# Routed expert blocks scattered into two tables of token rows instead of one

**Profile.** One profiled execution on the slowest core, in us unless ns is written; L12 is line 12 of the kernel. 1 busy time (PEld: TensorE's weight loads), 2 busy tenths in 40 slices (PEclk: granted clock), 3 DMA queues, 4 the chain that ended last, 5 costly groups with the idle time before them and its releaser, 6 DMA issues. The chain is left out here.

```text
span 3564.4 us, 47063 instructions
## 1 busy us (share of the span) xinstructions
PE 3319.5 (93%) x18017; PEld 2823.4 (79%) x18017; DVE 2552.8 (72%) x3696; ACT 1822.4 (51%) x2490; POOL 1115.7 (31%) x665
## 2 busy tenths in 40 slices
PE   7999789799999999995997899999999999899999
PEld 4987568577877878784876677889999998688787
DVE  3453565878988989895344845569988886688786
ACT  3332542578887888886221344333348872233332
POOL 0000300267777787771000000001013334344341
PEclk9999999899999999997998999999999999999999
DMA  5353113477777777785211211236568889999996
GB/s 193 130 173 115 52 54 102 182 255 247 257 251 249 252 244 259 250 269 166 83 59 40 76 36 60 101 133 227 187 232 314 338 334 399 361 377 373 357 369 226
DMA packets 259679, 747.02 MB, mean 210 GB/s; under 512 B 52640, under 2 KB 112816, under 8 KB 225024
## 3 DMA queue, kind: packets, MB, share of 16 engines
q1 hardware_dynamic: 178224, 570.77, 44.2%
q0 software_dynamic: 81232, 173.25, 15.0%
HBM read 793.57 MB, written 110.65 MB: 254 GB/s over the span
## 5 line engine op out<-in xcount | busy, mean ns | idle before, releaser
L2022 DVE TENSOR_TENSOR w_lo<-w_raw,w_hi 128x2048 fp32r<-128x2048 f32 x285 | 652.3, 2289 | 103.5 <-ACT w_hi L1872 99.1
L1872 ACT ACTIVATE w_hi<-w_raw 128x2048 fp32r<-128x2048 f32 x288 | 551.5, 1915 | 29.3 <-DMA w_raw<-in_e_w,over_rows 25.2
L3061 POOL DMA_INDIRECT rows<-in_peer_u_rows,row_at x128 | 177.1, 1384 | 1230.9 <-DVE row_at L3237 805.5
L662 DVE TENSOR_TENSOR w_lo<-w,w_hi 128x1024 fp32r<-128x1024 f32 (+5 forms) x142 | 173.4, 1231 | 279.8 <-ACT w_hi L636 278.8
L1530 PE MATMUL ps_peer<-peer_xT_hi,w_hi 128*128 128x384 f32 x1024 | 352.8, 345 | 13.6 <-DVE w_lo L3152 13.5
L3152 DVE TENSOR_TENSOR w_lo<-w_raw,w_hi 128x2048 fp32r<-128x2048 f32 x128 | 293.0, 2289 | 98.5 <-ACT w_hi L3072 97.9
L2214 PE MATMUL ps_gu<-w_hi,h2T_hi 128*128 128x512 f32 x792 | 321.6, 406 | 26.7 <-DVE w_lo L2022 24.2
L1532 PE MATMUL ps_peer<-peer_xT_hi,w_lo 128*128 128x384 f32 x1024 | 343.5, 335 | 0.0
L1531 PE MATMUL ps_peer<-peer_xT_lo,w_hi 128*128 128x384 f32 x1024 | 343.5, 335 | 0.0
L636 ACT ACTIVATE w_hi<-w 128x1024 fp32r<-128x1024 f32 (+5 forms) x142 | 149.7, 1063 | 350.2 <-DMA w<-in_w_in 228.3
L1530 PE MATMUL ps_peer<-w_hi,coef_hi 128*128 128x512 f32 x768 | 301.6, 393 | 24.6 <-DVE w_lo L3152 22.5
(11 more groups left out here) (546 smaller groups left out, 8281.6 us busy)
## 6 DMA issues: line engine op xcount, KB each, us to landing
w_raw<-in_e_w SPq DMA_DIRECT2D x195, 1024.0 KB, 6.4
w_raw<-in_peer_u SPq DMA_DIRECT2D x64, 1024.0 KB, 6.0
w_raw<-in_peer_v SPq DMA_DIRECT2D x64, 1024.0 KB, 9.2
w<-in_w_in SPq DMA_DIRECT2D x60, 512.0 KB, 4.8
acts<-act_out SPq DMA_DIRECT2D x64, 384.0 KB, 6.6
gates<-gate_tile SPq DMA_DIRECT2D x6, 4096.0 KB, 17.1
gates_back<-gates SPq DMA_DIRECT2D x16, 1536.0 KB, 15.4
act_back<-acts SPq DMA_DIRECT2D x64, 384.0 KB, 10.7
```

Of the source, the lines that this page charges most:

```text
L1872: nc.scalar.activation(w_hi[:, slot(n), :], w_raw[:, slot(n), :], ACT.Copy).then_inc(hi_done.sem, 1)
L2022: nc.vector.tensor_tensor(w_lo[:, slot(n), :], w_raw[:, slot(n), :], w_hi[:, slot(n), :].bitcast(F32), ALU.subtract).then_inc(lo_done.sem, 1)
L3061: nc.gpsimd.indirect_dma_start(out=row(i), out_offset=None, in_=src, in_offset=bass.IndirectOffsetOnAxis(ap=row_at[:, which, k:k + 1], axi ...
```

**Starting point.**

| what | value |
| --- | --- |
| time, median of 3 runs | 3558.47 us (3551.72 to 3573.37) |
| time of the profiled execution | 3566.24 us |
| its span | 3564.4 us |
| PE busy | 3319.5 us, 93% |
| DVE busy | 2552.8 us, 72% |
| ACT busy | 1822.4 us, 51% |
| POOL busy | 1115.7 us, 31% |
| the 95 indirect scatters (line 1824) | 740.8 to 1645.1 us (first and last start), 219.5 us of POOL, landing after 7.8 us (median) |

**Task.**

```python
def moe_ffn(h, w_router, b_router, w_e_gate, w_e_up, w_e_down, w_sh_gate, w_sh_up, w_sh_down):
    ...
    def expert_block(acc, blk):
        tok, wt, e = blk
        yb = swiglu(h_pad[tok], w_e_gate[e], w_e_up[e], w_e_down[e]) * wt[:, None]
        return acc.at[tok].add(yb), None
    routed, _ = lax.scan(expert_block, jnp.zeros((n + 1, d), h.dtype), ...)
    return swiglu(h, w_sh_gate, w_sh_up, w_sh_down) + routed[:n]
...
    y = moe_ffn(h2, ...)
    return x + g_ffn * y.reshape(b, s, d)
```

**Modification.** There are two tables, `expert_rows_0` and `expert_rows_1`. The shared expert's blocks are stored in the first; the second is filled with zeros at the start of the stage, by four stores from an SBUF tile that GpSimd clears. Even routed blocks add into the first table and odd ones into the second, so that a scatter waits only for the scatter two blocks before it. At the end both tables are read back, and VectorE adds the two halves of a tile ahead of the multiplication by the gate row. The loads of `meta` now wait for the stores of the zeros (the zero tile lies over `meta`).

```diff
--- before.py
+++ after.py
@@ -1688,6 +1688,8 @@
     meta = core.sb("meta", [META, D], high=True)
     stat = core.sb("rows_stat", [P, 4, 2 * T + 1])
     rows = core.alias(h2, "token_rows", [P, T, D], F32)
+    odd_rows = core.alias(w_hi, "odd_rows", [P, T, D], F32)
+    zeros = core.alias(meta, "zero_rows", [P, D], F32)
     gate_row, final_row = core.alias(lists, "gate_row", [P, D], F32), core.alias(pick, "final_g", [P, D], F32)
     junk = core.alias(w_raw, "rows_junk", [P, D], F32)
     xn = keep["xn_2"] = core.alias(w_hi, "xn_2", [P, T + 1, D], F32)
@@ -1748,6 +1750,9 @@
         @block.sync
         def _(sp):
             keep_and_fetch(sp)
+            sp.wait_ge(wslot_clear.sem, wslot_clear.at(2))
+            for t in range(T):
+                sp.dma_start(scratch["expert_rows_1"][t * P:(t + 1) * P, :], zeros[:]).then_inc(rows_kept.sem, 16)
 
             def refill(sp, n):
                 w, part = units[n]
@@ -1768,6 +1773,7 @@
             sp.wait_ge(route_dve.sem, step["tables"])
             sp.dma_start(gate_row[:], scratch["gate_rows"][1].partition_broadcast(P)).then_inc(gains_in.sem, 16)
             sp.dma_start(final_row[:], a["final_norm_g"].partition_broadcast(P)).then_inc(gains_in.sem, 16)
+            sp.wait_ge(rows_kept.sem, 80)
             sp.dma_start(meta[:], a["meta"]).then_inc(gains_in.sem, 16)
             sp.wait_ge(x_turned.sem, NB - T)
             sp.dma_start(x[:], scratch["x_kept"].rearrange("(t p) d -> p t d", p=P)).then_inc(x_back.sem, 16)
@@ -1775,7 +1781,8 @@
                 sp.wait_ge(stored[s].sem, 16 * len(range(s, NB, NO)))
             sp.wait_ge(out_done.sem, 2 * NB)
             for t in range(T):
-                sp.dma_start(rows[:, t, :], scratch["expert_rows"][t * P:(t + 1) * P, :]).then_inc(part_in[t].sem, 16)
+                for dst, half in ((rows, "expert_rows_0"), (odd_rows, "expert_rows_1")):
+                    sp.dma_start(dst[:, t, :], scratch[half][t * P:(t + 1) * P, :]).then_inc(part_in[t].sem, 16)
 
         @block.gpsimd
         def _(pool):
@@ -1812,20 +1819,21 @@
             def put(b):
                 pool.wait_ge(out_done.sem, 2 * b + 2)
                 if b < T:
-                    pool.dma_start(scratch["expert_rows"][b * P:(b + 1) * P, :], ob[:, b % NO, :]) \
+                    pool.dma_start(scratch["expert_rows_0"][b * P:(b + 1) * P, :], ob[:, b % NO, :]) \
                         .then_inc(stored[b % NO].sem, 16)
                     return
                 if b == T:
                     pool.wait_ge(stored[0].sem, 32)
                     pool.wait_ge(stored[1].sem, 32)
                 else:
-                    pool.wait_ge(stored[(b - 1) % NO].sem, 16 * ((b - 1) // NO + 1))
+                    pool.wait_ge(stored[b % NO].sem, 16 * (b // NO))
                 r = at_row[b - T]
                 nc.gpsimd.indirect_dma_start(
-                    out=scratch["expert_rows"], out_offset=bass.IndirectOffsetOnAxis(ap=tok[:, r:r + 1], axis=0),
+                    out=scratch[f"expert_rows_{b % 2}"], out_offset=bass.IndirectOffsetOnAxis(ap=tok[:, r:r + 1], axis=0),
                     in_=ob[:, b % NO, :], in_offset=None, bounds_check=S - 1, oob_is_err=False, compute_op=ALU.add) \
                     .then_inc(stored[b % NO].sem, 16)
 
+            nc.gpsimd.memset(zeros[:], 0.0).then_inc(wslot_clear.sem, 1)
             put(0)
             low(3)
             put(1)
@@ -1833,12 +1841,12 @@
             put(2)
             low(5)
             put(3)
-            pool.wait_ge(rows_kept.sem, 16)
+            pool.wait_ge(rows_kept.sem, 80)
             pool.wait_ge(route_dve.sem, step["tables"])
             for b in range(T, T + 4):
                 take_rows(b)
             pool.wait_ge(wk_kept.sem, 16)
-            pool.wait_ge(wslot_clear.sem, wslot_clear.at(1))
+            pool.wait_ge(wslot_clear.sem, wslot_clear.at(2))
             take_weights(T)
             for n in refills:
                 if freed(n) < T:
@@ -2157,7 +2165,8 @@
                     low(n)
 
             def add(t):
-                dve.wait_ge(part_in[t].sem, b_part[t] + 16)
+                dve.wait_ge(part_in[t].sem, b_part[t] + 32)
+                link(nc.vector.tensor_tensor(rows[:, t, :], rows[:, t, :], odd_rows[:, t, :], ALU.add))
                 link(nc.vector.tensor_tensor(rows[:, t, :], rows[:, t, :], gate_row[:], ALU.mult))
                 nc.vector.tensor_tensor(x[:, t, :], x[:, t, :], rows[:, t, :], ALU.add).then_inc(added.sem, 1)
 
@@ -2338,7 +2347,7 @@
     core.hold(w_hi, xn)
     for n in range(len(units)):
         (w_over if over(n) else w_in)[slot(n)].base += 16
-    rows_kept.base += 16
+    rows_kept.base += 80
     x_kept.base += 16
     x_back.base += 16
     added.base += T
@@ -2346,7 +2355,7 @@
     varied.base += 2 * T + 2
     rooted.base += 2 * T + 1
     for part in part_in:
-        part.base += 16
+        part.base += 32
 
 
 
@@ -3474,7 +3483,7 @@
 def scratch_tensors(nc):
 
     shapes = {"gates": (P, TC, PNK, CT), "acts": (P, PNK, SD), "x_kept": (S, D), "gate_rows": (2, D), "h2_rows": (S, D), "slot_weights": (TOPK * S, 1),
-              "expert_rows": (S, D)}
+              "expert_rows_0": (S, D), "expert_rows_1": (S, D)}
     return {n: nc.dram_tensor(n, shape, F32).ap() for n, shape in shapes.items()}
```

**Predicted.** The prediction took TensorE to set the pace in the routed blocks; -14 us there and +7 us for tail and zeros gave -7 us, or 3551 us, 8 in 10 between 3532 and 3573.

**Effect.** Faster: a run takes 0.89% less time than it did.

| | before | after |
| --- | --- | --- |
| time, median | 3558.47 us (5 runs, 3546.38 to 3573.37) | 3531.89 us (5 runs, 3530.07 to 3536.96) |
| ratio | | 0.9911, 95% interval 0.9885 to 0.9936 |
| span of the profiled execution | 3564.4 us | 3535.2 us |
| first to last scatter start | 740.8 to 1645.1 us | 739.6 to 1608.4 us |
| last scatter start to the next stage's first `hT` evacuation | 34.6 us | 41.0 us |

The kernel became 26.6 us faster by the medians; the two profiled spans differ by 29.2 us. The routed blocks take 868.8 us instead of 904.4 us, 35.6 us less. The tail behind them gives 6.4 us back. What lies ahead of the first scatter differs by 1.2 us.

The account below looks back on a forecast made before the run.

Parts of the forecast that it names:

- Which engine matters: In the routed blocks TensorE sets the pace, waiting 23.5 us on late weight gathers; GpSimd's 78.0 us of waits are mostly slack.
- How much of the idle time comes back: In the routed blocks, at most TensorE's 23.5 us, only where gathers were issued late; half taken, -12 us.
- The clock: In the routed blocks, the clock that TensorE's stalls cost comes back: -2 us.
- The tail: After the last scatter, itself hardly earlier: four more 1.2 us operations, +4.9 us, and loads delaying the first addition, +1 us.
- The zeros: At the stage's start, 2 MB of zeros are written while the first weights load: +1 us at most.
- The way to be slower: In the routed blocks, two scatters in flight slow each other and weight gathers: +24 us, 3589 us; slower by over 1%: 0.06.

**Why the prediction was partly right and wrong in size.**

**The main cause.** The change made the kernel 26.6 us faster (3558.47 to 3531.89 us, ratio 0.9911, interval 0.9885 to 0.9936) because GpSimd no longer waits for the previous scatter to land, which it had done 40 times for 83.0 us in sum. That wait set back the one stream in which GpSimd also issues the weight gathers of the overflow blocks: six of the 31 tightest gathers were issued only 5.9 us before their use, though they take about 9 us to land, and behind each of the six TensorE stood idle, in five cases with a stretch at the lower clock after it. With the change none of them is issued less than 9.4 us before its use. With only the old wait put back into the changed kernel, TensorE's stalls on weights were 24.5 us again and the time was 3563.49 us, so all of the gain hangs on this one line.

**Which engine matters: right, but GpSimd had no slack.** The prediction said that TensorE sets the pace and that its 23.5 us of idle time for weight halves follow late gathers. The six stalls follow the six late gathers one by one. It also called GpSimd's 78.0 us of waiting mostly slack. For 78.0 us of waits the stage gave back 35.6 us, nearly half; and with 40 more small gathers on GpSimd, 1.7 us each on average, the stage grew by 2.7 us for each. Between 1000 and 1300 us of the changed kernel GpSimd's instructions, with the 0.3 us ahead of each, fill the whole time. So the stream had no slack to give.

**How much of the idle time comes back: the step that failed.** The prediction took half of the 23.5 us, since a gather may be late for its transfer and not for its issue. All of it came back: idle time ahead of the gate and up products fell from 26.7 to 3.3 us. Slow transfers were a small part of the reason: had the six late gathers been issued 9.6 us ahead like most, with their landings (7.7 to 12.9 us) unchanged, about 5 of ScalarE's 25 us of waiting would have stayed, by an estimate from these numbers, most of it behind the one that took 12.9 us. And that part went too: the tightest gathers landed after 9.1 us (median) and at most 12.9 us before, 9.2 and 10.1 us after. Two more runs bound it. Forty small gathers more on GpSimd gave 21 stalls between 760 and 1590 us, where no scatter waited for a landing, and 3641.67 us. Taking GpSimd's slot weight gathers away instead, with one table and the old wait, left 76.7 us of waits for landings but no stall, and the same stage of 870.9 us as against 868.8 us. A wait on GpSimd costs what it can't make up before the next gather is due.

**The clock: right in kind, a fifth of its size.** The prediction took -2 us. The same gate and up matmuls took 925.2 us instead of 935.8 us, -10.6 us. This is the second term that was mis-sized. In the kernel before the granted clock fell to 0.51 from 1095 to 1100 us, right behind TensorE's stall of 6.75 us, and was back at 1.00 after; between 1000 and 1300 us it was 0.98 on average before and 1.00 after. The Trainium skill, "TensorE: Matmul & The Clock Gate", Part 1, says that the array's clock is throttled by default, at 1.2 GHz, and that activity releases it to 2.4 GHz; the rows around this stall agree with it. Five of the six stalls were so paid twice, once idle and once slow; behind the shortest, 1.61 us, the clock stayed at 1.00.

**The tail: right.** The prediction gave it +6 us: +4.9 us for four additions of 1.2 us and +1 us for the first loads. It measured +6.4 us (34.6 to 41.0 us from the last scatter to the next stage); 1.7 us of it lie between the last scatter and the first operation on a tile (9.5 to 11.3 us). With the second read-back and the addition left out it was 34.2 us, and that run took 3525.72 us. It was also right that the last scatter can't start much earlier within its block: in the changed kernel its wait ended with the last output activation, and no longer with a landing.

**The zeros: nothing.** The prediction allowed +1 us. The first scatter starts at 739.6 us against 740.8 us before, and at 740.5 us in the run that only left out the second read-back and the addition.

**The sum.** -23.4 us of idle time, -10.6 us of slow matmuls, another -1.6 us in the stage that these groups don't show, -1.2 us ahead of it and +6.4 us behind it make -30.4 us, against 29.2 us between the spans. The prediction had -12, -2, +1 and +6, and 3551 us. The time fell just below its range, which began at 3532 us.

**The way to be slower didn't come.** Two accumulating scatters were feared to slow each other and the gathers. In the trace of the changed kernel 51 scatters started before the previous one had landed, and the median landing went from 7.8 to 9.3 us, but the gathers landed only 0.4 us later by the median and TensorE had no stall on weights.

**What to carry to other kernels.**

When an engine issues many things in order, a wait in its stream is priced by the slack of the stream, not by the length of the wait: look for what stands behind it, and compare the time from issue to use with the time from issue to landing. A share of busy time that leaves room doesn't prove slack: GpSimd was busy for 78% of the time between 1000 and 1300 us in the kernel before and for 87% in the changed one, and there 40 additional gathers of 1.7 us each on average cost 2.7 us each. A stream without slack also stays late after a single wait: 53 us behind a wait of 2.86 us a gather was still issued 3.7 us later than usual. And where TensorE's idle stretches last several microseconds, add to them what the lower clock takes behind each. Last, look at what the other engines do when a transfer is issued: here it decided whether a scatter kept GpSimd for 1.6 us or for up to 3.7 us.

**What the runs showed of the hardware that was not expected.**

- GpSimd got no time back from the shorter wait. Its scatters took 2311 ns on average before and 3148 ns after, so that scatters and their waits for landings make 219.5 + 83.0 = 302.5 us before and 299.1 + 9.3 = 308.4 us after. How long one takes follows from what VectorE does when it starts. VectorE makes the low half of a weight tile by a subtraction of 2.29 us (`w_lo`). A scatter that started while it ran ended 1.4 to 1.6 us after its end, whatever that made of its length (1.6 to 3.7 us); all others took 1.55 to 1.64 us. This holds for every one of the 570 scatters in the six traces, 444 of the first kind and 126 of the second. It holds likewise for the gathers between them: their end lies 0.9 to 1.0 us after the subtraction's, or they are 1.0 to 1.1 us long. One scatter of each kind, of the kernel after (it ends 1.49 us after the subtraction) and of the kernel before (start, length):

```profile
1195.87 2.29 DVE L2030 TENSOR_TENSOR w_lo<-w_raw,w_hi 128x2048 fp32r<-128x2048 f32 x1 [0.67 <-ACT w_hi L1880]
1196.37 3.28 POOL L1831 DMA_INDIRECT expert_rows<-block_out,slot_token  x1 [0.31 <-issue]
```

```profile
1251.88 1.22 DVE L2040 TENSOR_TENSOR h2T_lo<-ps_x,h2T_hi 128x1024 fp32r<-128x1024 f32 x1
1252.79 1.62 POOL L1824 DMA_INDIRECT expert_rows<-block_out,slot_token  x1 [0.30 <-issue]
```

- So the saved waits turned into time in which the subtraction held the scatters: 92 of the 95 scatters started under one after the change, 71 before. Having another scatter in flight isn't the reason for their length. No run changed VectorE's work, so that the subtraction is the cause is read from the times alone.
- The Trainium skill, "SBUF — State Buffer", "SBUF: two separate sides", says that VectorE and GpSimd share one pair of SBUF ports as an exclusive lock, which goes for a whole instruction to whichever starts first; it names VectorE operations in a two-port mode, and those with two SBUF inputs against a GpSimd operation that reads SBUF. The subtraction has two SBUF inputs, and the traces agree as far as GpSimd is held by it. They don't agree the other way round: in the kernel before, 256 of these subtractions started while a GpSimd transfer was being issued and took 2.28 to 2.30 us, as did the others; a scatter issued at 1202.68 us took its 1.61 us, and the subtraction that started at 1202.81 us its 2.28 us.
- The profile's length of such a scatter isn't its transfer: it showed 3.3 us (median) on GpSimd and 9.3 us to the landing in the changed kernel. The Trainium skill, "Perfetto Trace Analysis", "DMA Instruction — SWDGE (GPSIMD)", says that the reported end is that of writing the descriptors, not of moving the data; the trace agrees.
